# Second causal attention of a two-block model: results made token-major and scaled as they are read

### What does this kernel compute?

```python
# nsa_mix, 12 heads in 2 groups of 6; o_c over 31 compressed keys, o_s and o_w over up to 512 keys
gates = sigmoid(gates)                                  # per token, head and branch
s_c = q @ kc.T * scale - slope * dist_c ;  o_c = masked_softmax(s_c) @ vc
s_s = q @ ks.T * scale - slope * dist   ;  o_s = masked_softmax(s_s) @ vs
s_w = q @ kw.T * scale - slope * dist   ;  o_w = masked_softmax(s_w) @ vw
o = gates[0] * o_c + gates[1] * o_s + gates[2] * o_w
# memory_attention, 4 heads over 256 memory rows, no mask
o_mem = softmax(q_mem @ k_mem.T * scale) @ v_mem
mix = concatenate([o, o_mem]) @ w_out
```

### What was edited?

The probabilities are no longer scaled; TensorE waits for `exp_done` in place of `p_scaled`. The value products are turned round: the turned probabilities are stationary, the values move, and the result is token-major, 128 tokens x 64, in columns 0 to 127 of bank 6 or 7 (one step, two tasks, per bank). VectorE's `finish` inverts the two sums, multiplies them by the gates, and reads the results out with that factor: the first branch writes rows in memory, the second adds to them. `nOR` are the two buffers of rows. When half a pair (two tiles) is complete, TensorE turns it back into columns 256 to 511 of the step's bank: for a token pair, two products of the compressed probabilities and two products of the rows with the identity accumulate there; for a memory pair there are two transposes. ScalarE and VectorE take high and low parts of 256 columns at a time. The compressed turns move to steps 0, 1, 2 and 4 and into columns 128 to 511 of those banks. Sums and minima have 16 places rather than 8. The list gets one step more at its end. The first attention of this block (`attend_pairs("mla")`) stays.

```diff
-    def row_task(out, q, k, scale, bias, W, v, pair, o, t, gate=None, first=True, last=True):
+    def row_task(out, q, k, scale, bias, W, v, pair, o, t, gate=None, first=True, last=True, keep=8):
...
+    ROW_STEPS = len(ATT["nsa"][0]) // 2
+    PAIR_OF, ROW_TURNS, CMP_TURNS = {}, {}, {0: 0, 1: 1, 2: 2, 4: 3}
+    for q, j in enumerate((6, 7, 0, 1, 2, 3, 4, 5)):
+        begin, per_half = (4 * q, 2) if j >= 6 else (8 * (q - 1), 4)
+        for v in range(begin, begin + 2 * per_half):
+            PAIR_OF[v] = (j, nOR[q % 2])
+        for half in range(2):
+            ROW_TURNS[min(begin + (half + 1) * per_half + 1, ROW_STEPS)] = (j, half, nOR[q % 2])
...
# TensorE
+            for u in range(N // 2 + 4):
...
+                        pe.wait_ge(sem["exp_done"], at("exp_done", (name, m)))
...
+                v = u - 3
+                bank = ps[6 + v % 2]
+                if v >= 2:
+                    pe.wait_ge(sem["rows_read"], at("rows_read", v - 2))
+                    if v - 2 in ROW_TURNS:
+                        j, half, _ = ROW_TURNS[v - 2]
+                        pe.wait_ge(sem["pair_split"], at("pair_split", (name, j, half)))
...
+                if v in ROW_TURNS:
+                    j, half, rows = ROW_TURNS[v]
+                    pe.wait_ge(sem["rows_read"], at("rows_read", ("half", j, half)))
+                    for e in range(2):
+                        o, t = bank[:, 256 + e * P:256 + e * P + P], 2 * half + e
+                        if j < HEADS // 2:
+                            pe.matmul(o, VBD[:, j % 2, :], nCT[:, t, j // 2, :], start=True, stop=False)
+                            ins = pe.matmul(o, rows[:, t, :], ident[:], start=False, stop=True)
+                        else:
+                            ins = pe.transpose(o, rows[:, t, :], ident[:])
...
+                if 0 <= v < ROW_STEPS:
+                    a, b = 2 * v, 2 * v + 1
+                    pe.wait_ge(sem["pt_copied"], at("pt_copied", (name, b)))
+                    for m in (a, b):
+                        parts = len(tasks[m]["values"])
+                        for i, rows in enumerate(tasks[m]["values"]):
+                            ins = pe.matmul(bank[:, 64 * (m % 2):64 * (m % 2) + 64], PTs[m % 4][:, i * P:(i + 1) * P], rows,
+                                            start=i == 0, stop=i == parts - 1)
+                    ins.then_inc(sem["weighted"], step("weighted", (name, v)))
...
# ScalarE, at odd n
+                v = (n - 7) // 2
+                if n % 2 and v in ROW_TURNS:
+                    j, half, _ = ROW_TURNS[v]
+                    act.wait_ge(sem["pair_turned"], at("pair_turned", (j, half)))
+                    if v < ROW_STEPS:
+                        act.wait_ge(sem["weighted"], at("weighted", (name, v)))
+                    act.activation(nHH[:, j, 256 * half:256 * half + 256], ps[6 + v % 2][:, 256:512],
+                                   ACT.Copy).then_inc(sem["pair_high"], step("pair_high", (name, j, half)))
...
# VectorE, at odd n with v = (n - 9) // 2
+            def finish(v):
+                dve.wait_ge(sem["weighted"], at("weighted", (name, v)))
+                if v in ROW_TURNS:
+                    dve.wait_ge(sem["pair_high"], at("pair_high", (name, *ROW_TURNS[v][0:2])))
+                if v in CMP_TURNS:
+                    dve.wait_ge(sem["cmp_pt_copied"], at("cmp_pt_copied", CMP_TURNS[v]))
...
+                    link(dve.reciprocal(RD[:, c:c + 2], DS[:, c:c + 2]))
+                    link(dve.tensor_tensor(RD[:, c:c + 2], RD[:, c:c + 2], nG[:, t, 2 * j:2 * j + 2, br + 1], ALU.mult))
...
+                for g in range(2):
+                    o, w, dst = bank[:, 64 * g:64 * g + 64], RD[:, c + g:c + g + 1], rows[:, t, 64 * g:64 * g + 64]
+                    if j >= HEADS // 2 or br == 0:
+                        ins = dve.tensor_scalar(dst, o, w, None, ALU.mult)
+                    else:
+                        ins = dve.scalar_tensor_tensor(out=dst, in0=o, scalar=w, in1=dst, op0=ALU.mult, op1=ALU.add)
```

More of the change, by code:

```diff
@@ L325, in build @@
     KBD = at_off("cmp_k_spread", [P, 2, NC], rg + 85 * KB)
+    nOR = [at_off(f"nsa_o_rows{i}", [P, TT, P], xt0 + (6 + 2 * i) * KB) for i in range(2)]
     nGT = at_off("nsa_gates_t", [P, SEQ], xt0 + 30 * KB)
@@ L458, in row_task @@
         tk.update(bank=6 + pair % 2, rows=slice(o, o + 64), cols=slice(P * t, P * t + P), first=first, last=last,
-                  pair=pair, opens=o == 0 and t == 0 and first, closes=o == 64 and t == TT - 1 and last)
+                  pair=pair, tile=t, opens=o == 0 and t == 0 and first, closes=o == 64 and t == TT - 1 and last)
         if tk["opens"]:
@@ L489, in nsa_tasks @@
         opened.clear()
-        mem_tasks(out, nQM, nKV)
+        mem_tasks(out, nQM, nKV, 16)
         for i in range(HEADS // 2):
@@ L722, in product_beside, with attend_pairs @@
                     slot += 1
-        def attend_pairs(name, beside=None):
+        def attend_pairs(name):
             tasks, SBs, PTs = ATT[name]
@@ L749, in attend_pairs @@
                         pe.wait_ge(sem["pair_split"], at("pair_split", (name, tasks[a]["behind"])))
[L750 to L755, removed]
                     parts = len(tasks[a]["values"])
@@ L1057, in free @@
                 if t == 3:
-                    pe.wait_ge(sem["pair_split"], at("pair_split", (name, tasks[-1]["pair"])))
+                    pe.wait_ge(sem["pair_split"], at("pair_split", (name, 7) if name == "mla" else (name, 5, 1)))
             return free
@@ L1295, in attend_pairs, with attend_rows @@
                     act.activation(HH[:, j, :], ps[tasks[n - 8]["bank"]][:], ACT.Copy).then_inc(sem["pair_high"], step("pair_high", (name, j)))
-                if beside:
-                    beside(n)
+        def attend_rows(beside):
+            name = "nsa"
+            tasks, SBs, PTs = ATT[name]
+            N = len(tasks)
+            for n in range(N + 8):
+                if n < N:
+                    act.wait_ge(sem["masked"], at("masked", (name, n)))
+                    (a, b, m, d), = tasks[n]["heads"]
+                    act.activation(SBs[n % 6][:, a:b], SBs[n % 6][:, a:b], ACT.Exp, bias=m, scale=-1.0,
+                                   accum_out=d).then_inc(sem["exp_done"], step("exp_done", (name, n)))
+                if 4 <= n < N + 4:
+                    m = n - 4
+                    act.wait_ge(sem["p_turned"], at("p_turned", (name, m)))
+                    if m >= 4:
+                        act.wait_ge(sem["weighted"], at("weighted", (name, m // 2 - 2)))
+                    w = P * len(tasks[m]["turns"])
+                    act.activation(PTs[m % 4][:, 0:w], ps[4 + m % 2][:, 0:w], ACT.Copy).then_inc(sem["pt_copied"], step("pt_copied", (name, m)))
+                v = (n - 7) // 2
[6 more added lines that the diff above has]
+                                   ACT.Copy).then_inc(sem["pair_high"], step("pair_high", (name, j, half)))
+                beside(n)
         first_rows()
@@ L1736, in attend_pairs @@
                         sb = tk["view"](SBs[m % 6])
[L1737 to L1740, removed]
+                        ins = dve.tensor_scalar(sb, sb, rd, None, ALU.mult)
                         ins.then_inc(sem["p_scaled"], step("p_scaled", (name, m)))
```

109 lines of the change are left out of this document (81 added, 28 removed).

### What does the profiler show before the change?

The page is one execution under the profiler, slowest core; times in us unless marked ns, Lnnn a source line. Parts: engine busy times, 40 slices in busy tenths (PEclk is TensorE's granted clock), DMA queues, the critical chain, the costliest instruction groups (busy, mean ns, idle before and its releaser), DMA issues.

```text
span 3084.6 us, 36470 instructions
## 1 busy us (share of the span) xinstructions
PE 2996.2 (97%) x15462; PEld 2499.2 (81%) x15462; DVE 1251.0 (41%) x1775; ACT 1070.5 (35%) x1851; POOL 159.1 (5%) x186
## 2 busy tenths in 40 slices
PE   7999999999999999999799999999999988999998
PEld 6888888888889788888668888888888865688887
DVE  3364343332334633325554333332332558543223
ACT  3323244443444322213663222222222247532221
POOL 1000000020001000001000000010000023100000
PEclk9999999999999999999999999999999989999999
DMA  5423222232222223322203232342222410123322
GB/s 188 136 97 108 96 96 83 82 95 84 76 76 76 83 95 96 99 101 87 79 3 108 96 96 96 109 139 82 96 96 96 130 44 15 50 74 96 97 99 78
DMA packets 134978, 280.00 MB, mean 91 GB/s; under 512 B 20362, under 2 KB 33082, under 8 KB 134688
## 3 DMA queue, kind: packets, MB, share of 16 engines
q1 hardware_dynamic: 125232, 247.17, 24.7%
q0 software_dynamic: 9584, 30.50, 3.1%
HBM read 271.23 MB, written 4.25 MB: 89 GB/s over the span
## 4 chain that ended last, share of the span: by engine, by line
PE 89%; DVE 6%; ACT 2%; issue 2%; DMA 1%; SPq 0%; POOL 0%; POOLq 0%; DVEq 0%; ACTq 0%
PE bank L545 25%; PE bank L547 25%; PE bank L546 24%; PE bank L702 2%; PE bank L681 2%; PE bank L556 2%; PE bank L735 2%; PE bank L559 1%; PE bank L558 1%; PE bank L760 1%; PE bank L743 1%; PE bank L690 1%; DVE n_p L1738 1%; PE bank L662 1%; DVE xt_low L1573 0%
## 5 line engine op out<-in xcount | busy, mean ns | idle before, releaser
L1554 DVE TENSOR_TENSOR w_low<-raw,w_high 128x2048 fp32r<-128x2048 f32 (+1 forms) x212 | 479.3, 2261 | 1224.6 <-ACT w_high L1181 1218.6
L545 PE MATMUL bank<-xt_high,w_high 128*128 128x512 f32 x1984 | 779.3, 393 | 3.3 <-DVE w_low L1554 2.9
L547 PE MATMUL bank<-xt_high,w_low 128*128 128x512 f32 x1984 | 773.3, 390 | 0.0
L546 PE MATMUL bank<-xt_low,w_high 128*128 128x512 f32 x1984 | 772.7, 389 | 0.0
L1181 ACT ACTIVATE w_high<-raw 128x2048 fp32r<-128x2048 f32 (+1 forms) x212 | 400.2, 1888 | 909.2 <-PE bank L547 909.2
L545 PEld LDWEIGHTS bank<-xt_high,w_high 128*128 128x128 f32 x1984 | 372.4, 188 | 80.5 <-DVE w_low L1554 3.4
L547 PEld LDWEIGHTS bank<-xt_high,w_low 128*128 128x128 f32 x1984 | 372.1, 188 | 79.4
L546 PEld LDWEIGHTS bank<-xt_low,w_high 128*128 128x128 f32 x1984 | 372.6, 188 | 76.3
L547 PE MATMUL bank<-w_high,hidden_low 128*128 128x512 f32 x640 | 249.0, 389 | 0.0
L545 PE MATMUL bank<-w_high,hidden_high 128*128 128x512 f32 x640 | 249.0, 389 | 0.0
L546 PE MATMUL bank<-w_low,hidden_high 128*128 128x512 f32 x640 | 249.0, 389 | 0.0
(11 more groups left out here) (347 smaller groups left out, 4032.5 us busy)
## 6 DMA issues: line engine op xcount, KB each, us to landing
raw<-in_ffn_w_gu SPq DMA_DIRECT2D x80, 1024.0 KB, 5.1
raw<-in_ffn_w_down SPq DMA_DIRECT2D x44, 1024.0 KB, 5.0
raw<-in_b_w_in SPq DMA_DIRECT2D x40, 1024.0 KB, 5.2
raw<-in_a_w_in SPq DMA_DIRECT2D x24, 1024.0 KB, 5.1
raw<-in_a_w_out SPq DMA_DIRECT2D x8, 1024.0 KB, 4.9
raw<-in_ffn_w_gu SPq DMA_DIRECT2D x16, 512.0 KB, 4.6
raw<-in_w_out SPq DMA_DIRECT2D x5, 1024.0 KB, 5.0
raw<-in_w_mem_kv SPq DMA_DIRECT2D x4, 1024.0 KB, 5.2
```

Of the source, the lines that this page charges most:

```text
L545: pe.matmul(o, lh, rh, start=start, stop=False, skip_group_check=True)
L546: pe.matmul(o, lh, rl, start=False, stop=False, skip_group_check=True)
L547: return pe.matmul(o, ll, rh, start=False, stop=stop, skip_group_check=True)
L1554: dve.tensor_tensor(homes[n][1][:, 0:w], RAW[n % 2][:, 0:w], homes[n][0][:, 0:w].bitcast(F32), ALU.subtract).then_inc(sem["w_low_ready"], ...
```

### How fast was the old version?

| | us |
|---|---|
| median of 3 runs | 3084.47 (3084.37 to 3088.34) |
| the profiled execution's own time | 3086.38 |
| its span | 3084.6 |
| TensorE busy | 2996.2 (97%) |
| VectorE busy | 1251.0 (41%) |
| ScalarE busy | 1070.5 (35%) |
| GpSimd busy | 159.1 (5%) |

### What was expected?

The prediction took TensorE as the bound, on the chain of waits for 89% of the span, with little to hide behind. Second part +18.6 and first part -4 gave +14.6 us: 3084.5 + 14.6 = 3099 us, range 3090 to 3109.

### Did it help?

Change in run time: +0.40%.

The changed kernel takes 3099.2 us (median of 6 runs, 3095.72 to 3102.82) against 3086.6 us for the kernel before on the same chips (6 runs, 3084.37 to 3088.34): a ratio of 1.0040, 95% interval 1.0030 to 1.0051. It is slower by 12.6 us. Forecast were +14.6 us, 3099 us, with a range of 3090 to 3109.

A forecast was written before the change was run, and what follows sets the result against it.

The forecast's parts named there:

- Price of a record of value products: In this attention, each record turned round takes 0.108 us on TensorE against 0.0545 before: +4.3 us a pair.
- TensorE's sum of a pair: TensorE's work in one pair of heads: 18.1 + 4.3 + 1.05 = 23.4 us.
- Turning back: On TensorE, two groups of 8 records a pair: 2 x 1.05 us for 1.05 now, +1.05 us.
- Waits: TensorE's waits in a pair, at its shortest step and for a late copy: 0.3 us, between 0 and 2.1.
- Pair: One pair of heads in this attention takes near 23.7 us, against 21.28 before.
- second part: This attention from 2548.42 to its end, the regular pairs and the list's end: 138.0 us against 119.4, +18.6 us.
- The list's end: TensorE's steps after the five regular pairs: 3.5, 2.9 and 1.9 us, then an added step of 2.25 us.
- First part: This attention's memory tasks and start of pair 0, 42.0 us before: net -4 us, between -7 and -1.7.
- `finish`: VectorE's inversion, product, two bank reads and handovers: 0.9 us each, eight a pair make 7.2 us, beside TensorE's work.
- (a): Rival on value products: moving columns set the price, a record costs no more than today's; 3075 us, chance 0.05.
- (b): Rival in the pairs: new waits replace the old, 2.1 us a pair, 12 in all; 3111 us, chance 0.07.
- (c): Rival: the first part gives back more as busier TensorE keeps 2.4 GHz; 3093 us, far form 3088, chance 0.07.

The follow-up runs named there:

- the changed kernel with both edits: Changed kernel with GpSimd's distance biases only as wide as this attention reads them, and ScalarE's copy ahead of its exponential: 3091.7 us, ratio 1.0019.

### Why the prediction held, and where its steps missed

**Sign, cause and size.** TensorE was the engine to watch; VectorE's relief was real and worth less than what TensorE paid. Undoing the form alone turns +12.6 us into -4.2, and doing it alone costs +13.7.

**Luck in the total.** It came within 2 us, its parts did not. The stage grew by 9.7 us where 14.6 were forecast. Of the 12.1 us between the two profiled spans, 1.3 lie ahead of the stage and are not the change's, and the 1.1 behind it were in no term of the sum.

**Price of a record of value products: right to 4%.** 0.108 us was taken from the earlier trace rows; four records lie between the groups of 12 and 16 (1.38, from 2579.82 to 2581.20, and 1.83), 0.1125 each, against 0.0545 before. Between 64 and 128 the number of moving columns made no difference at this width: the products of the turning-back, with 128 moving columns, take 0.22 for two records, 0.11 each. The Trainium skill, "TensorE: Matmul & The Clock Gate", "LDWEIGHTS (loading the stationary operand)", gives an estimated 107 ns for a load of 128 columns; the trace agrees within 6%. The Trainium skill, same page, section "Back-to-back issue gap", has N/2.4 plus 2.5 ns for an isolated matmul, which the prediction cited, and says that in a stream of loads and matmuls both set the spacing. The trace agrees with the second: 64 moving columns cost twice what 128 did.

Why the old form costs half is less clear than the prediction has it. The two forms differ in the stationary columns, in the moving ones, and in that the old one alternates between two halves, and no run separates these. One short group in the trace of the kernel before has 64 stationary and 32 moving columns, with four records in a row on one half:

```profile
2104.14 0.43 PE L1113 MATMUL bank<-cmp_hidden,cmp_w_t 128*64 128x32 f32 x8
```

Its records start 0.03 us apart (0.43 less the last one's 0.22, over seven steps). So 64 stationary columns without alternation can go faster than 0.0545, and the prediction's reading of 0.0545 as the load of 64 columns is not shown; the 128 moving columns may set it.

**TensorE's sum of a pair: 23.4 predicted, 21.8 measured.** This is the step that missed. Each group of value products was given a fixed 0.15 us; in the new form it has next to none (1.83 for 16 records is 0.03 above 16 x 0.1125). With the record at 0.1125 for 0.108 that makes -0.6 us a pair. The turns in front of them end 0.1 us earlier, eight times: -0.8. Turning back costs 0.89 a half, not 1.05: -0.3. All three look like one thing, the step from one kind of group to the next. The earlier trace rows have it only between unlike operands (128 stationary columns, then 64 on one half of the array); I carried it into a list where both are 128 wide. The runs show the size, not the reason.

**Waits: 0.3 predicted, 0.8 measured.** They were of the kind named (a copy behind exponentials). Narrower biases alone left the pair at 22.60 us; with ScalarE's order turned as well they were gone.

**Pair: 23.7 predicted, 22.61 measured; second part 138.0 and 133.3.** The pairs account for -6.2 us of this difference (5.7 x 1.1), the two ends give +1.5.

**The list's end: 10.6 predicted, 11.1 measured.** The idle time ahead of the last turning-back is 1.12 us, as said (1.2). But the turning-back then took 1.70 us, not 1.05, and the output product's first four records 1.76 us for 0.92. Behind the idle time the granted clock was at its lower level, 1.2 GHz. The changed kernel's timeline, and two stretches with the clock as the number behind the busy times:

```profile
2672.40 3.68 PE L821 MATMUL bank<-nsa_v_rows,n_pt 128*128 128x64 f32 x32
2677.21 0.77 PE L809 MATMUL bank<-cmp_p_t,cmp_v_spread 128*128 128x128 f32 x2 [1.12 <-DVE nsa_o_rows L1851]
2677.77 0.64 PE L810 MATMUL bank<-ident,nsa_o_rows 128*128 128x128 f32 x2
2678.19 0.63 PE L809 MATMUL bank<-cmp_p_t,cmp_v_spread 128*128 128x128 f32 x2
2678.62 0.63 PE L810 MATMUL bank<-ident,nsa_o_rows 128*128 128x128 f32 x2
2678.91 0.77 PE L555 MATMUL bank<-w_high,mix_high 128*128 128x512 f32 x1
2679.48 0.63 PE L556 MATMUL bank<-w_low,mix_high 128*128 128x512 f32 x1
2679.91 0.63 PE L557 MATMUL bank<-w_high,mix_low 128*128 128x512 f32 x1
2680.33 0.50 PE L555 MATMUL bank<-w_high,mix_high 128*128 128x512 f32 x1
2680.67 0.39 PE L556 MATMUL bank<-w_low,mix_high 128*128 128x512 f32 x1
```

```profile
2677.21:2678.91 1.70, 1.70 (x9) 1.70 (x9) 0.00 (x0) 0.00 (x0) 0.00 (x0) 0.50 0.00 0
2678.91:2680.67 1.76, 1.76 (x7) 1.43 (x6) 0.42 (x1) 0.38 (x1) 0.00 (x0) 0.53 0.00 0
```

The prediction counted the wait and not what the clock does after it: 0.65 us in the turning-back and 0.84 behind it.

**First part: -4 predicted, -4.1 measured.** The terms were not all as priced. The panel's split cost more than said: VectorE's part took 2.94 us, its first 0.8 beside GpSimd (2.29 before), ScalarE then waited 2.4 us for a mask, and TensorE ran at 1.2 GHz for some 8 us. Other terms must have given back more than said; which ones is not shown. And the agreement to 0.1 us is luck: with narrow biases the changed kernel took 39.0 us for the same part, at a mean clock of 0.76 for 0.84.

**`finish`: 0.9 predicted, 0.9 measured** where GpSimd did not interfere (0.16, 0.16, and 0.48 for the two reads, with handovers). Reads from the bank were not stretched (280 ns on average, with and without narrow biases), as expected. What I had not expected is that the 128x2 product of sums and gates is: 0.92 us once a pair for 0.16. It was covered: in the changed kernel with both edits it still took 0.60 once a pair, and TensorE was busy throughout.

**Rivals.** (a), moving columns, is refuted by two runs. (b), new waits, was there at 0.5 us a pair more than allowed, not at 2.1. (c), a first part that gives much more back, did not come: its clock rose only from 0.76 to 0.84.

### To carry over

On a list that TensorE bounds, price a matmul by its stationary columns as well as its moving ones: where each product brings a new stationary operand, one with 64 stationary and 128 moving columns, of two that alternate on the two halves of the array, cost half of what one with 128 stationary and 64 moving columns does. Before moving work away from an engine that looks slow, find out why an instruction takes longer than its kind does elsewhere: here three quarters of the possible gain of dropping the scaling came from making GpSimd's tiles no wider than they are read. And before adding buffers, try the order of two instructions on an engine off the critical path: the copy ahead of the exponential gained 7.8 us by itself, one more step of depth nothing.

### What did the runs show of the hardware beyond that?

- A VectorE instruction with both operands in memory can be stretched by GpSimd however small it is: 128x2 took 0.92 us for 0.16 where it began just behind GpSimd's product (0.60 where that product was 512 columns wide for 896), and 1.01 beside GpSimd's sum, in the changed kernel with the old form of value products. It did not wait for the end of the product, and a later one beside the same product took 0.16. Instructions that read a bank kept their time. From the changed kernel, VectorE and GpSimd:

```profile
2576.74 0.92 DVE L1843 TENSOR_TENSOR small<-small,nsa_gates 128x2 f32<-128x2 f32 x1
...
2578.74 0.16 DVE L1843 TENSOR_TENSOR small<-small,nsa_gates 128x2 f32<-128x2 f32 x1
...
2576.71 2.45 POOL L2351 TENSOR_SCALAR n_bias<-nsa_dist 128x896 f32<-128x896 f32 x1 [13.31 <-DVE small L1869]
```

- The handover from turns to value products took 0.1 us less where both have 128 stationary columns. Why is open.
- The memory tasks ran at a mean clock between 0.57 (30.5 us, the kernel before with the new form) and 0.85 (23.1 us, the changed kernel) in the twelve profiled executions. The changed kernel with narrow biases has the same work for TensorE there and took 25.2 us at 0.73. Which level the stretch gets was not controlled by any run, so stages of single executions can differ by 2 us and more for this alone.
